# Decoder layer on eight cores: places of the first weight units, order of the up splits around the merges, and the count of filler products at the norm

### What is the reference?

```python
def layer(h):
    q_a, kc, vc, ks, vs, kw, vw, g_a, q_b, k_b, v_b, gate_a, gate_b = split(h @ w_in)
    o_a = nsa_attention(...)            # compressed, selected and window branches
    o_b = banded_attention(q_b, k_b, v_b, window=128, sinks)
    merged = sigmoid(gate_a) * (o_a @ w_branch_a) + sigmoid(gate_b) * (o_b @ w_branch_b)
    h = layer_norm(alpha * h + merged @ w_out)
    return layer_norm(alpha * h + square(relu(h @ w_up)) @ w_down)   # D_MODEL 1024, D_FF 4096
```

### Which lines change?

The units kv0 to kv3 and kb get places of their own in memory that holds queries later; q0 to q3 and v0 are the first holders of the five large places, and their loads wait for nothing. Units up0 and up1 no longer use the high places at 123 and 139; up2 and up3 are the first to use them. ScalarE splits up0 and the first half of up1 ahead of the first copy of the merged rows, and the rest of up1 and up2 ahead of the second; VectorE splits up0 between the two merges. Three products without a reader stand at the norm where five stood.

```diff
-RAW_RING = ([(3 + 8 * i, 0, LAST) for i in range(5)] + [(67, INPUT_READ + 6, LAST), (WINDOW_KEYS_AT, U["out0"], LAST)]
+INPUT_AT = [198 + 2 * i for i in range(KT // 2)]
+RAW_RING = ([(at, U["kv0"] + i, U["kv0"] + i) for i, at in enumerate(INPUT_AT)] + [(QUERIES_AT, U["kb"], U["kb"])]
+            + [(3 + 8 * i, U["q0"], LAST) for i in range(5)] + [(67, INPUT_READ + 6, LAST), (WINDOW_KEYS_AT, U["out0"], LAST)]
...
-           + [(186, LATE + 2, LAST, LATE)] + [(at, U["up0"], LAST, U["out0"]) for at in (123, 139)])
+           + [(186, LATE + 2, LAST, LATE)] + [(at, U["up2"], LAST, U["out0"]) for at in (123, 139)])
...
@@ SyncE, load_unit
             if RAW_BEFORE[n] is not None:
                 sp.wait_ge(unit_done, RAW_BEFORE[n] + 1)
+            elif n <= INPUT_READ:
+                pass
...
@@ ScalarE
-        for half in range(2):
+        def merged_out(half):
             act.wait_ge(merged_turned, half + 1)
             act.activation(turned[:, half * HT:(half + 1) * HT, :],
                            ps[:, MT_BANK + half, :].rearrange("p (t q) -> p t q", t=HT), ACT.Copy).then_inc(mt_ready, 1)
-        for name in ("up0", "up1", "up2"):
-            split(U[name])
+
+        split(U["up0"])
+        split_half(U["up1"], 0)
+        merged_out(0)
+        split_half(U["up1"], 1)
+        split(U["up2"])
+        merged_out(1)
...
@@ VectorE
-        for half in range(2):
-            merge(half)
-        for name in ("up0", "up1", "up2"):
+        merge(0)
+        split(U["up0"])
+        merge(1)
+        for name in ("up1", "up2"):
             split(U[name])
...
@@ TensorE
         pe.wait_ge(gated, 4)
-        for _ in range(5):
+        for _ in range(3):
             pe.matmul(ps[:, UP_BANK[1], :], turned[:, 0, :], turned[:, 0:HT, :].rearrange("p t q -> p (t q)"),
                       start=True, stop=True)
         turn_normed(0)
```

More of the change, by code:

```diff
@@ L315, in layer, with raw_slot @@
     UNIT = 2 * D_MODEL
-    def raw_slot(name, at, dt=F32):
+    def raw_slot(name, at, most, dt=F32):
         if at in (TURNS_AT, TURNS_AT + 16):
             return sb(name, at, [P, 4, 2, HALF], dt)[:, :, 0, :]
-        return sb(name, at, [P, UNIT], dt)
-    w_raw = [raw_slot(f"w_raw{i}", at) for i, (at, _, _) in enumerate(RAW_RING)]
-    w_lo = [raw_slot(f"w_lo{i}", at, F32R) for i, (at, _, _) in enumerate(RAW_RING)]
+        return sb(name, at, [P, min(UNIT, most)], dt)
+    most = [max(UNITS[n][1] * UNITS[n][2] for n in range(len(UNITS)) if RAW_SLOT[n] == i) for i in range(len(RAW_RING))]
+    w_raw = [raw_slot(f"w_raw{i}", at, most[i]) for i, (at, _, _) in enumerate(RAW_RING)]
+    w_lo = [raw_slot(f"w_lo{i}", at, most[i], F32R) for i, (at, _, _) in enumerate(RAW_RING)]
     w_hi = [sb(f"w_hi{i}", at, [P, UNIT], F32R) for i, (at, _, _, _) in enumerate(HI_RING)]
```

### What did one profiled run look like?

One profiled execution on the slowest core, in us unless ns is written; L12 is line 12 of the kernel. 1 busy time (PEld: TensorE's weight loads), 2 busy tenths in 40 slices (PEclk: granted clock), 3 DMA queues, 4 the chain that ended last, 5 costly groups with the idle time before them and its releaser, 6 DMA issues.

```text
span 308.6 us, 4338 instructions; the slowest of 8 cores (306.1 to 308.6 us)
## 1 busy us (share of the span) xinstructions
PE 293.8 (95%) x1572; PEld 242.7 (79%) x1572; DVE 249.1 (81%) x373; ACT 211.1 (68%) x329; POOL 46.0 (15%) x55
## 2 busy tenths in 40 slices
PE   8799997999999999999999999999999999999991
PEld 3388885999998887788877786658788888888880
DVE  2479779997976799999997992977989889889486
ACT  3465586565679598979789962616979779779430
POOL 4003000045011411883262000000000000000000
PEclk9799999999999999999999999999999999999997
DMA  7998789025783078303837999999999999996001
GB/s 166 305 331 255 265 277 320 32 68 195 218 267 140 0 244 302 139 4 134 273 136 223 292 326 337 340 334 345 331 337 317 346 315 332 348 333 255 0 0 68
DMA packets 14949, 71.37 MB, mean 231 GB/s; under 512 B 1424, under 2 KB 1696, under 8 KB 8528
## 3 DMA queue, kind: packets, MB, share of 16 engines
q1 hardware_dynamic: 14624, 70.36, 68.4%
q0 software_dynamic: 304, 0.74, 1.1%
HBM read 70.57 MB, written 0.52 MB: 230 GB/s over the span
## 4 chain that ended last, share of the span: by engine, by line
PE 73%; DVE 15%; DMA 4%; ACT 3%; issue 2%; POOL 1%; SPq 0%; DVEq 0%; ACTq 0%
PE ps L1241 46%; PE ps L1289 7%; PE ps L1573 4%; DVE w_lo L946 4%; PE ps L1439 4%; PE ps L1426 4%; PE ps L1411 4%; DVE cx_raw L982 3%; DMA x_raw<-x_t 3%; ACT w_hi L715 2%; DMA w_raw<-w_q 2%; DVE cx_lo L988 1%; PE ps L1604 1%; DVE pt_lo L1088 1%; PE ps L1635 1%
## 5 line engine op out<-in xcount | busy, mean ns | idle before, releaser
L946 DVE TENSOR_TENSOR w_lo<-w_raw,w_hi 128x1024 fp32r<-128x1024 f32 (+3 forms) x122 | 134.2, 1145 | 20.2 <-ACT w_hi L715 19.3
L715 ACT ACTIVATE w_hi<-w_raw 128x1024 fp32r<-128x1024 f32 (+3 forms) x122 | 113.0, 981 | 11.3 <-DMA w_raw<-w_q 6.5
L1241 PE MATMUL ps<-w_hi,turned_hi 128*128 128x512 f32 x64 | 25.9, 405 | 0.7 <-DVE turned_lo L1194 0.7
L1241 PE MATMUL ps<-w_hi,turned_lo 128*128 128x512 f32 x64 | 25.1, 392 | 0.0
L1241 PE MATMUL ps<-w_lo,turned_hi 128*128 128x512 f32 x64 | 25.0, 391 | 0.0
L1088 DVE TENSOR_TENSOR pt_lo<-ps,pt_hi 128x512 fp32r<-128x512 f32 (+1 forms) x32 | 21.2, 683 | 3.7 <-ACT pt_hi L815 3.4
L1241 PE MATMUL ps<-w_hi,u_hi 128*128 128x256 f32 (+1 forms) x96 | 21.7, 321 | 0.5 <-DVE u_lo L1212 0.5
L1241 PE MATMUL ps<-w_lo,u_hi 128*128 128x256 f32 (+1 forms) x96 | 21.5, 319 | 0.0
L1241 PE MATMUL ps<-w_hi,u_lo 128*128 128x256 f32 (+1 forms) x96 | 21.5, 318 | 0.0
L815 ACT ACTIVATE pt_hi<-ps 128x512 fp32r<-128x512 f32 (+1 forms) x32 | 18.1, 596 | 3.0 <-PE ps L1426 2.8
L1241 PE MATMUL ps<-w_hi,xh 128*128 128x256 f32 (+3 forms) x56 | 18.8, 335 | 0.2 <-DVE v_all L972 0.2
(11 more groups left out here) (197 smaller groups left out, 663.0 us busy)
## 6 DMA issues: line engine op xcount, KB each, us to landing
w_raw<-w_up SPq DMA_DIRECT2D x16, 1024.0 KB, 18.1
w_raw<-w_down SPq DMA_DIRECT2D x16, 1024.0 KB, 20.2
w_raw<-w_gate SPq DMA_DIRECT2D x8, 1024.0 KB, 7.3
w_raw<-w_q SPq DMA_DIRECT2D x4, 1024.0 KB, 6.8
w_raw<-w_cmp_w SPq DMA_DIRECT2D x4, 1024.0 KB, 7.9
w_raw<-w_branch SPq DMA_DIRECT2D x4, 1024.0 KB, 5.8
w_raw<-w_out SPq DMA_DIRECT2D x4, 1024.0 KB, 14.2
x_raw<-x_t SPq DMA_DIRECT2D x7, 512.0 KB, 12.2
```

Of the source, the lines that this page charges most:

```text
L715: act.activation(hi_of(n)[:, tiles], unit(w_raw, RAW_SLOT, n)[:, tiles], ACT.Copy).then_inc(w_hi_ready, 1)
L946: dve.tensor_tensor(lo_of(n)[:, tiles], unit(w_raw, RAW_SLOT, n)[:, tiles], hi_of(n)[:, tiles], ALU.subtract).then_inc(w_lo_ready, 1)
L1241: done = pe.matmul(to, stat, moving[columns], start=first and n == 0, stop=last and n == 2)
```

### How long did it take before?

| stretch, us from the start | TensorE busy | VectorE busy | ScalarE busy | TensorE clock | DMA share |
|---|---|---|---|---|---|
| 30.0 to 47.5 (queries) | 17.50 of 17.50 | 13.32 | 11.49 | 1.00 | 0.82 |
| 47.5 to 70.0 (values) | 20.11 of 22.50 | 21.75 | 13.42 | 1.00 | 0.38 |
| 70.0 to 160.0 (attention) | 89.21 of 90.00 | 78.68 | 71.45 | 1.00 | 0.52 |
| 185.0 to 207.5 (output, norm) | 21.63 of 22.50 | 14.51 | 7.82 | 1.00 | 1.00 |
| 207.5 to 298.0 (MLP) | 89.90 of 90.50 | 75.78 | 69.34 | 1.00 | 0.83 |
| 298.0 to 308.6 (last norm) | 3.76 of 10.60 | 6.52 | 0.29 | 0.83 | 0.14 |

### What was predicted before the run?

The prediction took TensorE to bound all three places of the change, apart from short gaps. It summed -2.0 + 4.9 - 1.5 = +1.4 us to 313.4 us, put 313.7 us as likeliest for a lower clock, range 310.8 to 316.5 us.

### What happened to the run time?

The edit cost 1.4% of the run time.

The changed kernel took 316.67 us (median of four executions; 316.56 us over the three comparable ones, 315.24 to 316.78) for 311.91 us before: a ratio of 1.0137, 95% interval 1.0103 to 1.0171, or 3.2 to 5.3 us slower.

The account below looks back on a forecast made before the run.

Parts of the forecast that it names:

- The wait: At the merge: first copy stands behind splits of up0 and half of up1; output product starts near 192.6 us, +4.9 us.
- The clock: At the merge: TensorE's idle gap of almost 5 us may lower its clock; 313.7 us likeliest, where the sum gave 313.4.
- The start: At the start: with loads free, q3 streams in right behind q2, about 2 us sooner; gain carried on, -2.0 us.
- The norm: At the norm: six filler passes take 2.6 us, where ten took 4.46 us; transposes come 1.5 us sooner, -1.5 us.
- Nothing comes back later: After the merge: little of the +4.9 us comes back, as up3 and down0 are still split behind the norm.
- The strongest way to the other side: At the merge: up units land earlier, splits fit ScalarE's idle time, both gains stand alone, 308.5 us; faster overall: chance 0.18.

### Why was the prediction right about the direction and short on the size?

The main cause of the measured 1.0137 is the new order of splits and merges: the copy of the merged rows waits behind the loads of up0 and up1, so that the output product starts 5.15 us late on the slowest core, and TensorE's clock is low for its first passes. The order alone costs 1.0224, some 7.0 us of 311.3 us; the small places for kv0 to kv3 and kb alone give 0.9962, three fillers for five alone 0.9946, and the three multiply to 1.0130. With the order undone the rest of the change is faster, 0.9908.

- **The wait, forecast at +4.9 us: right.** The forecast read from the loads' landing times, 187.6 and 190.9 us, that ScalarE, which runs in order, would hold back the first copy of the merged rows until half of up1 was split, and start the output product near 192.6 us. On the slowest core of the changed kernel it started at 192.90 us. A single wait for up1 in front of the copy, with all the splits left behind it, cost as much as the whole order on cores 4 to 7, the only ones where both were compared (317.1 and 317.2 us for 313.2 us). With the order alone, the slowest core took 6.65 us from the transposes of the first merged half to the output product, for 1.88 us before, 4.8 us more. With the gap filled by unread products the order still cost 1.0085 / 0.9908 = 1.018, 5.6 us; this does not price the wait by itself, since these products held the start back by 4.3 us on every core, and on four of the eight past the end of the copy.
- **The clock, forecast at +0.3 us: the step that was mis-sized.** The forecast said that the idle gap of almost 5 us might lower TensorE's clock, and put 0.3 us on it (313.7 instead of 313.4 us). The granted clock was 0.59 for 7.3 us behind the gap on the slowest core, and the first twelve passes of the output product took 6.52 us for 3.60 us. On seven of eight cores they took 5.36 us or more. Keeping TensorE busy in the gap brought them back to 3.61 to 3.71 us on all cores and the time to 1.0085 for 1.0137, 1.6 us; as the two ratios have intervals of 0.3% each, the trace of the changed kernel is the better witness: 1.8 to 2.9 us on each core whose clock fell. The Trainium skill, "TensorE: Matmul & The Clock Gate", in the section "HAM oscillation — how this bites in real kernels", describes a wait for data that makes the next burst of products start throttled. The traces agree, with 0.59 behind the gap and 1.00 where it was filled.
- **The start, forecast at -2.0 us: probably too much.** The forecast let the query unit q3 land some 3 us behind q2, with q2 at its old time, and carried the gain on to the end. The small places alone gave 0.9962, 1.2 us, with an interval of 0.3 to 2.1 us. In the changed kernel q3 was indeed split 3.2 us behind q2 on the mean of the eight cores, for 4.5 us before, but q2 itself came 0.6 us later (1.6 us on core 0), so that q3 gained 0.7 us on the mean and 0.18 us on core 0, which sets the time. On core 0 the DMA moved 311 GB/s for 251 GB/s before between 25 and 40 us, a share of 0.91 for 0.74, so more was moved there, but not for q2. Why q2 comes later (more loads in one stream, or the other cores' loads) was not separated. The step that carries the gain on held: from the split of q3 to the transposes of the first merged half it took 146.5 to 146.6 us on every core, before and after.
- **The norm, forecast at -1.5 us: right.** Three fillers for five, and nothing else, gave 0.9946, 1.7 us. The trace has 4.14 us for 5.60 us from the first filler to the first up product, 1.5 us, at a clock of 1.00.
- **Nothing comes back later: right.** The first up product started 6.4 us later on the slowest core, and the kernel ended 6.4 us later.
- **The strongest way to the other side, 308.5 us with the up units in time:** it did not come, since up1 landed too late on all cores. But its number is what the kernel takes with the order undone, 308.83 us. That the numbers meet so closely is in part luck: the gain there was 2.9 us (0.9908 of 311.26 us), and 3.5 us was forecast, from 311.95 us.

Altogether the forecast of 313.7 us left out 1.3 to 2.6 us of clock and took some 0.8 us too much for the start. The two errors point the same way, and the time came out at the upper edge of the range of 310.8 to 316.5 us: 316.2 us by the ratio, 316.56 us by the median of the comparable executions.

### What carries over to other kernels?

Idle time of an engine that runs in order is free only for work whose data has landed: read the landing time of each load against the idle stretch before moving its split in front of something that the busiest engine waits for. Price a new gap on TensorE twice, by its length and by the passes behind it, and look at the granted clock there; if a gap cannot be avoided, unread products in it can save the second part, as long as they end before the data is there: here they held the product back by up to 2.6 us on four cores. When loads are set free at the start, ask which stretch of the stream was empty, and on which core, and whether the units before them still land when they did: here q2 came 0.6 us later on the mean.

### What did the runs show of the hardware that was not expected?

- The clock fell behind gaps as short as 2.03 to 2.91 us on six of the eight cores that had one of that length (the changed kernel and the order alone together), and stayed at its level behind gaps of 2.76 and 2.88 us; behind all eight gaps of 3.60 to 5.48 us it fell. Where it fell, the granted clock was 0.50 to 0.69 in the first 3.6 us of the passes, and the first twelve took 5.10 to 6.58 us for 3.60 us; on the other two cores it was 1.00.
- A fall of the clock need not cost anything. In the kernel before, the clock was 0.92 between 47.5 and 70 us on cores 2 to 6, behind gaps of 2.08 to 3.27 us, and 1.00 on the other three; yet all eight cores took 146.5 to 146.6 us from the split of q3 to the transposes of the first merged half. VectorE was busy there for 21.6 to 21.8 us of 22.5 us, and the slower products only used up a later wait of TensorE for it, 1.34 us on the three cores whose clock did not fall. One core lost time by it: with a clock of 0.85 in that stretch, core 4 of the kernel with unread products in the gap took 148.2 us. At the output product there was no wait behind the passes that could take up the loss.
- The cores of one execution, with the same program, differ by 5.0 us in when up1 is there for the copy (copy at 187.08 to 192.04 us), though their copies came within 2.4 us of each other before (184.14 to 186.56 us). A wait for a load puts that spread on the path, and the slowest core sets the time.
